# A two-block transformer on one core: the first block's projections inside its attention, and transposes through a ring of four banks

### What is the reference?

```python
def hybrid_mixer(xn, positions, w_in, b_f, q_norm, w_uq, kv_norm, w_ukv, fox_out_norm, mla_out_norm, w_o):
    proj = xn @ w_in                                   # 256 x 1024 @ 1024 x 1960
    fq, fk, fv, f_logit, c_q, c_kv, k_rope = jnp.split(proj, offs, axis=-1)
    log_f_cum = jnp.cumsum(jax.nn.log_sigmoid(f_logit + b_f), axis=1)
    fox = causal_block_attention(fq, fk, fv, log_f_cum)          # 8 heads of 64
    fox = rms_norm(fox, fox_out_norm)
    q = (rms_norm(c_q, q_norm) @ w_uq).reshape(B, S, 8, 96)      # last 32 are rotated
    kv = (rms_norm(c_kv, kv_norm) @ w_ukv).reshape(B, S, 8, 128) # k_nope, v
    mla = causal_block_attention(q, k, v)
    mla = rms_norm(mla, mla_out_norm)
    return jnp.concatenate([fox, mla], axis=-1) @ w_o            # 256 x 1024 @ 1024 x 1024

for l in range(DEPTH):
    h = h + hybrid_mixer(rms_norm(h, attn_norm[l]), ...)
    h = h + hierarchical_moe(rms_norm(h, ffn_norm[l]), ...)
```

### What was edited?

In the first block's mixer, the second slab of fox values, the queries (`w_uq`), the keys and the latent values (`w_ukv`) are computed in `fill(g)` between the attention's steps. The output projection is cut by rows: the first half of the rows of `w_o` (fox's features) is multiplied as four `output_half(0)`, in steps 6 and 7, before the last values and after them, and the second half (mla's) behind the attention; VectorE adds each of the eight results to `x`. `turn_split` uses the ring `ps_v` of four banks, does not wait itself, and each matmul waits with `split_up_to(k)` for its own pair of tiles. The loads at the start have another order, `vecs` is copied after the first squares, in layer 0 the first `turned_hi` stands before the first splits, and the first expert slabs go into buffers in another order.

```diff
-        for a in (WIDTH, WIDTH + 256, 0, 256, 2 * WIDTH, 2 * WIDTH + 256):
+        for a in (WIDTH, WIDTH + 256, 0, 256, 2 * WIDTH):
             cols("w_in", l, a, 256)
         cols("w_uq", l, 0, 768, 2)
+        cols("w_in", l, 2 * WIDTH + 256, 256)
         cols("w_ukv", l, 0, 1024, 1)
...
-            def turn_split(src, nk):
+            def turn_split(src, nk, k0=0):
                 pe.wait_ge(xs_ready, n_xs.up())
                 for b in range(nk // 2):
-                    bank = bank_a()
-                    if b >= 2:
-                        pe.wait_ge(xT_lo, n_lo.n + b - 1)
+                    bank = bank_v()
...
-                    last.then_inc(a_full, 1)
-                    turn_banks.append((na.n, bank))
-                pe.wait_ge(xT_lo, n_lo.up(nk // 2))
+                    last.then_inc(v_full, 1)
+                    turn_banks.append((nv.n, bank))
+                    split_pair[k0 // 2 + b] = n_lo.up()
+
+            split_pair = {}
+
+            def split_up_to(k):
+                if k // 2 in split_pair:
+                    pe.wait_ge(xT_lo, split_pair.pop(k // 2))
...
+            def output_half(i):
+                w = half_weights(KD // 2, 256)
+                bank = bank_v()
+                for t in range(TT):
+                    for k in range(KD // 2):
+                        split_up_to(i * KD // 2 + k)
+                        last = mm3(bank[:, t * 256:(t + 1) * 256],
+                                   both(xT, ALL, i * KD // 2 + k, slice(t * P, (t + 1) * P)), both(w, ALL, k, ALL),
+                                   t == 0 and k == 0, k == KD // 2 - 1)
+                last.then_inc(v_full, 1)
+                done(v_full, nv.n)
...
                     if g >= 1:
                         values(g - 1)
+                late()
                 values(len(STEPS) - 1)
...
-                for _ in range(2):
-                    tokens()
+                tokens()
...
+                def fill(g):
+                    if g == 0:
+                        bank = bank_v()
+                        mm(bank[0:MLA_QK, 0:SEQ], turn1[0:MLA_QK, :], k_rope[0:MLA_QK, :],
+                           start=True, stop=True).then_inc(v_full, 1)
+                        queries()
+                        pe.wait_ge(qk_raw, n_raw.up(2))
+                        swap(0)
+                        swap(1)
+                    if g == 1:
+                        pe.wait_ge(qk_raw, n_raw.up(2))
+                        swap(2)
+                        swap(3)
+                        tokens()
+                    if g == 2:
+                        latent["w"] = keys()
+                    if g == 3:
+                        latent_values(latent["w"])
+                        output_slabs()
+                    if g == 6:
+                        turn_split(oc, KD // 2)
+                        output_half(0)
+                    if g == 7:
+                        output_half(0)
...
                 attention([head_views(qT, kT), lambda h: (qM[0:MLA_QK, h, :], kM[0:MLA_QK, h, :])],
-                          [(v1, HD, 1), (vM, HD, 1)], swaps, rotated)
-                turn_split(oc, KD)
+                          [(v1, HD, 1), (vM, HD, 1)], fill, rotated, (0, 1, 4), lambda: output_half(0))
+                output_half(0)
+                turn_split(oc, KD // 2, KD // 2)
                 for _ in range(4):
-                    tokens()
+                    output_half(1)
...
             def mixer1(l):
-                begin(8)
-                turned_hi(KD, lambda k: vec("attn_norm", KD * l + k))
+                if l == 0:
+                    turned_hi(KD, lambda k: vec("attn_norm", KD * l + k))
+                    begin(8)
+                else:
+                    begin(8)
+                    turned_hi(KD, lambda k: vec("attn_norm", KD * l + k))
...
+                    if g == 7:
+                        turned_lo(KD // 2, lambda k: vec("fox_out_norm", 4 * l + k))
+                        add_output(0)
...
+                    if g == 6:
+                        add_output(1)
...
+                attention(final, True, between)
+                add_output(2)
+                add_output(3)
+                turned_lo(KD // 2, lambda k: vec("mla_out_norm", 4 * l + k - 4), KD // 2)
+                for n in range(4):
+                    add_output(n, True)
...
         def _(sp):
+            sp.dma_start(x[:, :, :], io["x"][0].rearrange("(t p) d -> p t d", p=P)).then_inc(x_in, 16)
             sp.dma_start(cst[:, :], io["consts"]).then_inc(const_in, 16)
...
+                if q == 2:
+                    small_inputs()
```

More of the change, by code:

```diff
@@ L61 @@
 SLOTS_E = 12
+MIXER_SLABS = 14
 STAGES = 3
@@ L206, in build, with slab_of, expert_slot @@
         hT = part(r1, 0, 32, SEQ)
-        def expert_slot(n):
+        def slab_of(l, n):
             i = n % SLOTS_E
[L213 to L216, removed]
+            if i in (0, 1):
+                return ((l + 1) * MIXER_SLABS - 6 + i) % SLABS
+            if 6 <= i < 10:
+                return ((l + 1) * MIXER_SLABS - 10 + i) % SLABS
+            return None
+        def expert_slot(l, n):
+            i = n % SLOTS_E
+            if slab_of(l, n) is not None:
+                return slabs[:, slab_of(l, n), :]
+            return {2: part(r3, 2048, SLAB), 3: part(r3, 4096, SLAB), 4: part(r3, 6144, SLAB), 5: part(r2, 4096, SLAB),
+                    10: part(r3, 0, SLAB), 11: xs.rearrange("p t d -> p (t d)")}[i]
         decay1 = part(r2, 0, HEADS, SEQ)
@@ L508, in tokens, with output_slabs, attention @@
                         done(half_read, nread.up())
-            def attention(heads, vals, fill, before=lambda g: None):
+            def output_slabs():
+                q = nslab.up(4) - 4
+                first = len(slab_halves)
+                for i in range(2):
+                    for n in range(4):
+                        raw = slabs[:, (q + n) % SLABS, :].rearrange("p (k n) -> p k n", k=KD)
+                        slab_halves.append([q + n, raw[:, i * KD // 2:(i + 1) * KD // 2, :], None])
+                for n in range(4):
+                    slab_read.append((lo_ready, first + 4 + n + 1))
+            def output_half(i):
[3 more added lines that the diff above has]
+                    for k in range(KD // 2):
+                        split_up_to(i * KD // 2 + k)
+                        last = mm3(bank[:, t * 256:(t + 1) * 256],
[3 more added lines that the diff above has]
+                done(v_full, nv.n)
+            def attention(heads, vals, fill, before=lambda g: None, new_values=(), late=lambda: None):
                 banks = {}
@@ L538, in values @@
                     val, dv, share = vals[s]
+                    if g in new_values:
+                        pe.wait_ge(v_ready, n_v.up())
                     pe.wait_ge(pt_ready, n_pt.up())
@@ L630, in mixer1 @@
                 pe.wait_ge(xT_dve, n_xv.up())
[L631 to L639, removed]
@@ L654, in mixer1, with queries @@
[L654 to L665, removed]
+                def queries():
+                    w = slab(2, 768)
+                    for pair in range(HEADS // 2):
+                        bank = bank_a()
+                        for i in range(2):
+                            h = 2 * pair + i
+                            for k in range(2):
+                                last = mm(bank[0:MLA_QK, i * SEQ:(i + 1) * SEQ], w[:, k, h * MLA_QK:(h + 1) * MLA_QK],
+                                          cT[:, k, :], start=(k == 0), stop=(k == 1))
+                        last.then_inc(a_full, 1)
+                    read(a_full, na.n)
@@ new lines, in keys @@
+                def keys():
+                    w = slab(1, 1024)
+                    for pair in range(HEADS // 2):
+                        bank = bank_a()
+                        for i in range(2):
+                            h = 2 * pair + i
+                            last = mm(bank[0:HD, i * SEQ:(i + 1) * SEQ], w[:, 0, h * P:h * P + HD], cT[:, 2, :],
+                                      start=True, stop=True)
+                        last.then_inc(a_full, 1)
+                    return w
@@ new lines, in latent_values, with swap @@
+                def latent_values(w):
+                    for t in range(TT):
+                        bank = bank_v()
+                        last = mm(bank.rearrange("p (h d) -> p h d", h=HEADS), cT[:, 2, t * P:(t + 1) * P],
+                                  w[:, 0, :].rearrange("p (h d) -> p h d", h=HEADS)[:, :, HD:P], start=True, stop=True)
+                        last.then_inc(v_full, 1)
+                    read(v_full, nv.n)
+                def swap(pair):
+                    bank = bank_v()
+                    mm(bank[0:MLA_QK, :], turn1[0:MLA_QK, :], qM[0:MLA_QK, 2 * pair:2 * pair + 2, :],
+                       start=True, stop=True).then_inc(v_full, 1)
@@ L877, in mixer2 @@
                     features(v_full, 4, 512, 4 * (i // 2))
```

(99 more changed lines are left out.)

62 lines of the change are left out of this document (26 added, 36 removed).

### Where does the old version spend its time?

The page is one execution under the profiler, slowest core; times in us unless marked ns, Lnnn a source line. Parts: engine busy times, 40 slices in busy tenths (PEclk is TensorE's granted clock), DMA queues, the critical chain, the costliest instruction groups (busy, mean ns, idle before and its releaser), DMA issues.

```text
span 2003.0 us, 29372 instructions
## 1 busy us (share of the span) xinstructions
PE 1678.8 (84%) x11444; PEld 1388.0 (69%) x11444; DVE 732.0 (37%) x1557; ACT 678.7 (34%) x1147; POOL 795.7 (40%) x332
## 2 busy tenths in 40 slices
PE   5986788787987697777989888798969898779896
PEld 5876544345967543443988877797869788779885
DVE  4364311103454411003594333413338734432143
ACT  3342111112343211111436643354433465325442
POOL 3303000002403000001874547587847644548784
PEclk9968799998977799998999979899979998879998
DMA  6202499994302399995442225354524422244450
GB/s 233 95 1 110 192 421 422 422 422 187 111 0 91 162 415 422 422 422 236 169 169 106 105 85 210 111 177 166 190 104 170 147 105 106 86 178 174 163 189 22
DMA packets 55905, 386.55 MB, mean 193 GB/s; under 512 B 6256, under 2 KB 7664, under 8 KB 10480
## 3 DMA queue, kind: packets, MB, share of 16 engines
q1 hardware_dynamic: 55792, 385.01, 49.4%
HBM read 383.94 MB, written 1.05 MB: 192 GB/s over the span
## 4 chain that ended last, share of the span: by engine, by line
PE 57%; DMA 16%; DVE 11%; PEld 4%; issue 4%; DVEq 3%; ACT 3%; POOL 1%; SPq 1%; PEldq 0%; ACTq 0%
DMA r<-in_w_up 15%; PE ps_a L462 7%; PE ps_a L463 7%; PE ps_a L464 7%; PE ps_v L462 6%; PE ps_v L463 5%; PE ps_v L464 5%; PE ps_a L763 5%; PE ps_o L548 3%; DVE ps_o L1700 2%; PE ps_o L788 1%; PE ps_v L813 1%; PEld ps_v L462 1%; PEld ps_v L463 1%; PEld ps_v L464 1%
## 5 line engine op out<-in xcount | busy, mean ns | idle before, releaser
L1846 POOL TENSOR_TENSOR w_lo<-slabs,w_hi 128x1024 fp32r<-128x1024 f32 x328 | 795.5, 2433 | 1183.9 <-ACT w_hi L942 1182.5
L942 ACT CAST w_hi<-slabs 128x1024 fp32r<-128x1024 f32 x328 | 341.1, 1044 | 412.0 <-PE ps_v L464 284.9
L462 PE MATMUL ps_a<-xT_hi,w_hi 128*128 128x256 f32 (+1 forms) x1360 | 394.4, 290 | 12.2 <-DVEq L1278 6.5
L463 PE MATMUL ps_a<-xT_lo,w_hi 128*128 128x256 f32 (+1 forms) x1360 | 388.6, 286 | 0.0
L464 PE MATMUL ps_a<-xT_hi,w_lo 128*128 128x256 f32 (+1 forms) x1360 | 388.2, 285 | 0.0
L462 PEld LDWEIGHTS ps_a<-xT_hi,w_hi 128*128 128x128 f32 (+1 forms) x1360 | 264.7, 195 | 18.3 <-DVEq L1278 8.1
L462 PE MATMUL ps_v<-w_hi,xT_hi 128*128 128x256 f32 (+2 forms) x768 | 251.5, 327 | 30.6 <-DVE xT_lo L1283 22.9
L463 PEld LDWEIGHTS ps_a<-xT_lo,w_hi 128*128 128x128 f32 (+1 forms) x1360 | 264.6, 195 | 2.1 <-issue 2.0
L464 PEld LDWEIGHTS ps_a<-xT_hi,w_lo 128*128 128x128 f32 (+1 forms) x1360 | 264.5, 194 | 0.0
L463 PE MATMUL ps_v<-w_lo,xT_hi 128*128 128x256 f32 (+2 forms) x768 | 249.8, 325 | 0.0
L464 PE MATMUL ps_v<-w_hi,xT_lo 128*128 128x256 f32 (+2 forms) x768 | 249.4, 325 | 0.0
(11 more groups left out here) (257 smaller groups left out, 2407.6 us busy)
## 6 DMA issues: line engine op xcount, KB each, us to landing
slabs<-in_weights SPq DMA_DIRECT2D x162, 1024.0 KB, 4.8
slabs<-in_w_gate SPq DMA_DIRECT2D x40, 1024.0 KB, 20.0
slabs<-in_w_up SPq DMA_DIRECT2D x40, 1024.0 KB, 22.1
r<-in_w_down SPq DMA_DIRECT2D x40, 1024.0 KB, 25.4
r<-in_w_gate SPq DMA_DIRECT2D x24, 1024.0 KB, 22.9
r<-in_w_up SPq DMA_DIRECT2D x16, 1024.0 KB, 24.9
slabs<-in_w_down SPq DMA_DIRECT2D x16, 1024.0 KB, 18.1
xs<-in_w_up SPq DMA_DIRECT2D x8, 1024.0 KB, 26.0
```

The lines of the kernel that those rows point to most:

```text
L462: mm(o, w[0], y[0], start=start, stop=False, skip_group_check=True)
L463: mm(o, w[0], y[1], start=False, stop=False, skip_group_check=True)
L942: nc.scalar.copy(w_hi[:, j % STAGES, 0:n].rearrange("p (k n) -> p k n", n=src.shape[2]), src).then_inc(hi_ready, 1)
L1846: nc.gpsimd.tensor_tensor(lo, src, hi.bitcast(F32), ALU.subtract).then_inc(lo_ready, 1)
```

### How long did it take before?

| | before |
|---|---|
| time, median of 3 runs (lowest to highest) | 2006.34 us (2004.54 to 2006.44) |
| time of the profiled execution | 2004.81 us |
| its span | 2003.0 us |
| mean granted clock of TensorE | 0.908 |
| PE busy | 1678.8 us (84%) |
| VectorE (DVE) busy | 732.0 us (37%) |
| ScalarE (ACT) busy | 678.7 us (34%) |
| GpSimd (POOL) busy | 795.7 us (40%) |
| HBM read | 383.94 MB |

### What was expected?

PE, busiest in the first block's attention yet neither full nor fast, was taken as the bound, with moved work filling its holes. Mixers 34, turns 11 and start 4 us sum to 49 us, so 1958 us; range 1938 to 1982 us.

### What happened to the run time?

Run time went down by 2.4%.

| | before | after |
|---|---|---|
| time, median (lowest to highest) | 2005.44 us (1998.66 to 2006.44), 4 runs | 1954.51 us (1952.8 to 1956.46), 4 runs |
| span of the profiled execution | 2003.0 us | 1952.9 us |
| PE busy | 1678.8 us | 1650.3 us |
| span less PE busy | 324.2 us | 302.6 us |
| mean granted clock | 0.908 | 0.932 |

The ratio is 0.976 with a 95% interval of 0.9741 to 0.9778. The number of matmuls is the same, 11444. Of the 50.1 us by which the span fell, 21.6 us are idle time of PE and 28.5 us are busy time, that is, the same matmuls at a higher clock.

What follows compares the result with a forecast made beforehand.

Steps and rivals of the forecast that it cites:

- The turns: 2.3 us for each of five further turns, 11 us: Layer 1's first turn and four in the second block: VectorE's rate per pair stays, so half the wait is saved.
- The 4 us of wait per turn: PE's waits for xT_lo, 8.9 us between its transposes and 7.8 us after them, over four turns: 4 us each.
- 17 us per layer, 34 us in all: First block's two mixers: 11 us of hole filled, 2.8 us of norm wait covered, 3 us from the turn before w_o.
- the hole of 22 us: Layer 0's attention, 100 to 150 us: 22 us idle or lost to the clock; moved work fills half, 11 us.
- waited for by pair, 3 us: The turn before w_o in each mixer, now of two pairs and waited for by pair: 3 us saved per layer.
- One more half of w_o covers 2.8 us of the wait for the norm: End of each mixer's attention: a w_o half fills 2.8 us of PE's wait for the head norm on VectorE.
- The start: 4 us: Kernel start, waiting for a slab's load: x first and the small inputs behind two slabs save 4 us.
- Scores wait for VectorE: Mixers' attention: VectorE's added work delays scores and PE; 4 us lost in each of 16 steps gives 2020 us; slower 0.04.

### Why was the prediction right, and what in it was not?

The forecast was 1958 us, made of 34 us from the mixers, 11 us from the turns and 4 us from the start; 1954.51 us was measured. The sum was near, the terms were not: they erred in opposite ways, and that the sum came out near was luck.

**The main cause.** The gain is that of the new turns: transposes through four PSUM banks, and each matmul waiting for its own pair of tiles only. Put alone into the kernel before they gave 1954.96 us, the time of the whole change; the whole change without them took 1999.76 us against 2004.48 us before. The second block, where nothing else changed, went from 1045.0 to 1012.0 us with the whole change and to 1010.3 us with the new turns alone.

**"The turns: 2.3 us for each of five further turns, 11 us."** This term was more than three times too small: with the new turns alone layer 1's first turn and the second block gave 2.5 and 34.7 us, for three reasons. The second block has six turns, and its gated sum is waited for by pair as well (two waits of 6.1 us before, of 4.4 us after); the forecast counted four turns. Each gained 4.3 to 5.1 us, not 2.3 us: in the first of them the first matmul starts 3.30 us after the first transpose instead of 6.47 us, all of the wait and not half. The 4 us of wait per turn that were halved (to 2.3 us, where half of 4.2 us is 2.1 us) were a mean of the first block's turns, with the 5.4 us of the kernel's start in it; in the second block it was 3.0 us per turn (18.1 us in six). And the clock was left out: full speed came 5.3 us after the first transpose instead of 11.1 us, in a turn in which PE no longer stops twice. In the whole kernel with the turns alone, PE's busy time fell by 26.4 us and its idle time by 23.4 us, so more than half came through the clock. The Trainium skill ("TensorE: Matmul & The Clock Gate", section "What's actually happening") says that the throttled state is the default and activity releases it; the trace agrees: at the second block's first turn in the changed kernel the granted clock is 0.50 (1.2 GHz) behind the wait for the norm and 1.00 (2.4 GHz) a few microseconds into the projection:

```profile
922.50:926.00 3.50, 3.42 (x17) 3.45 (x17) 1.24 (x4) 1.88 (x6) 0.00 (x0) 0.50 0.00 0
...
928.00:930.00 2.00, 2.00 (x19) 2.00 (x18) 0.36 (x2) 0.04 (x1) 0.00 (x0) 1.00 0.00 0
```

**Ring or waits.** With the ring of four alone and the full wait kept, the kernel took 1996.52 us: PE's waits for xT_lo were 34.4 us against 34.8 us before. With the waits by pair they were 7.0 us and the time 1954.96 us. The last tile comes at VectorE's pace: with four banks the first matmul that waited for it started 6.2 us after the first transpose, with two 6.5 us. So only a matmul that does not ask for the last tile can start sooner. The forecast named that pace, but gave the one half of the wait that it counted to both parts together.

**"17 us per layer, 34 us in all" from the mixers.** Here the step failed that took the hole of 22 us, idle and lost clock together, and counted half of it as filled by whatever PE work was moved there. Between the cumulative sum and the end of `w_o`, PE's idle time in layer 0 was 20.4 us before and 20.5 us after (23.6 us with the new turns alone, in a mixer 7.4 us shorter); the two mixers gave 9.5 and 9.2 us, and the new turns alone had given 7.4 and 5.0 us of that. The term "waited for by pair, 3 us" in these 17 us, for the turn ahead of `w_o`, was too small: with the new turns alone it gave 5.5 and 5.0 us. The holes were there, but part of the moved work met new waits: three splits of `w_o` on ScalarE, 2.92 us, stand ahead of the copy that PE needs next (2.6 us of wait and a fall of the clock), and the first product with `w_o` waits 6.0 us for xT_lo, in order, with transposes and values behind it, because ScalarE's half of the turn stands behind its exponentials. The 6.0 us are not all new: with the new turns alone PE waits 5.7 us for probabilities at the same place. With the projections moved and `w_o` left whole behind the attention the kernel took 1942.26 us. So moving the projections was worth 12.7 us beside the new turns (with the new start in it, which is 1.2 us longer than with the turns alone), where the forecast had 34 us for the mixers, and cutting `w_o` cost 12 us. About half of those 12 us lie in the two mixers (2.5 and 3.9 us).

**"One more half of w_o covers 2.8 us of the wait for the norm."** The wait fell from 9.6 to 4.5 us per layer; the step held, and the wait fell by more, since two of the halves, 2.8 and 2.9 us, stand between the last transposes of the probabilities and this wait, and not one. But what cutting `w_o` cost elsewhere was larger: the mixers are 2.5 and 3.9 us shorter with `w_o` whole behind, although the wait is 9.4 us there.

**"The start: 4 us."** The sign was wrong. The first matmul did start at 24.2 us instead of 27.5 us, but ScalarE waits for the rotary angles, until 34.4 us, ahead of the fourth half's split. PE reached that half sooner and stood 2.15 us, the clock fell, and the sum started 3.0 us later than before, with the moved slab counted. With the sines behind the first slab's splits it started 5.2 us sooner, at 70.8 us, which is 2.2 us sooner than before with the slab counted, and the kernel took 1951.14 us.

**"Scores wait for VectorE" as the way to slower.** This did not come. PE's waits for VectorE ahead of the scores of the first block are 1.8 us in both layers, 3.8 us before, and VectorE's busy time in layer 0's mixer is 55.4 us, 54.0 us before. What stood in PE's way was the order of ScalarE's program, in the two places above.

Open: why the clock in parts that are equal, instruction by instruction, differs between these kernels, and so part of where the last 12 us lie; and what pair-wise waits would give on the ring of two, which was not tried. The 33 us of the second block are thus shown for the ring of four and the waits by pair together.

### What carries over to other kernels?

When a producer pair (here ScalarE and VectorE) fills an operand tile by tile, let the consumer wait by tile; more buffers without that only moved the wait here (34.8 to 34.4 us). Price a wait on a fast TensorE by the wait itself plus the stretch at half clock that follows it in the rows, which here was as large again (23.4 us of idle time and 26.4 us of busy time with the new turns alone). Before moving work into another engine's holes, look at what the helpers of that work (splits, evacuations) stand ahead of in their own programs: a hole in PE is only free if no other engine has to delay PE's next input to fill it.

### What did the runs show of the hardware?

The granted clock can rise behind transposes alone. In the kernel with the ring of four and the full wait, the 16 transposes of the second block's first turn ran at 0.50 without a stop, 9.28 us after the last work of PE, and the clock rose in the idle 2.6 us behind them, before any other matmul:

```profile
932.30 3.65 PE L433 MATMUL ps_v<-cst,x 128*128 128x128 f32 x16 [9.28 <-DVE x L1826]
```

```profile
934.00:936.00 2.00, 1.95 (x10) 1.55 (x8) 1.51 (x4) 1.38 (x6) 0.00 (x0) 0.50 0.00 0
936.00:938.00 2.00, 0.00 (x0) 0.00 (x0) 1.06 (x3) 0.63 (x2) 0.00 (x0) 0.83 0.01 4
938.00:940.00 2.00, 1.46 (x12) 1.46 (x13) 0.45 (x2) 0.00 (x0) 0.00 (x0) 1.00 0.00 0
```

It did not stay: from 940.1 to 943.5 us it was 0.50 again.

A short wait can cost more in clock than in time. At the start of the changed kernel a wait of 2.15 us was followed by some 7 us at half clock:

```profile
38.99 0.35 PE L479 MATMUL ps_v<-w_hi,xT_hi 128*128 128x168 f32 x1 [2.15 <-POOL w_lo L1963]
```

```profile
40.00:47.00 7.00, 7.00 (x37) 7.00 (x36) 3.72 (x19) 1.23 (x2) 3.59 (x2) 0.53 0.61 219
```

With the sines behind the first slab's splits both were gone and the cumulative sum started 5.2 us sooner, 3.0 us more than the wait.

One program also gets different clocks from one execution to the next: of 16 executions of the kernel before, one took 2000.21 us at a mean granted clock of 0.913 and another 2007.74 us at 0.907.
